# A decoder trunk's expert stage: the order of the paired experts' products and the units at which their small steps run

## The diff under test

For each pair and block the order of the units becomes big gate, big up, small out of the block before, small gate, small up, big out of this block. Before it was big gate, big out of the block before, big up, small gate, small out of the block before, small up. The units of the turns, of the selection matrices' turns (`SEL_AT`), the scatters and the drains move with it, and the first block's turns use banks 2 and 3 as the others do. The last big job's second scatter gets bank 2.

```diff
@@ -84,15 +84,17 @@
 
     LAST = len(BLOCK_UNITS) - 1
     STREAM, START = [], {}
-    for phase in range(JOBS * (LAST + 1)):
-        pair, b, j = phase // (2 * (LAST + 1)), phase // 2 % (LAST + 1), 2 * (phase // (2 * (LAST + 1))) + phase % 2
-        START[j, b] = len(STREAM)
-        if phase == JOBS * (LAST + 1) - 1:
-            STREAM += units_of(j, "gate", b) + units_of(j, "up", b) + units_of(j - 1, "out", b)
-            STREAM += units_of(j, "out", b - 1) + units_of(j, "out", b)
-        else:
-            before_out = [] if j < 2 and b == 0 else units_of(j, "out", b - 1) if b else units_of(j - 2, "out", LAST)
-            STREAM += units_of(j, "gate", b) + before_out + units_of(j, "up", b)
+    for pair in range(JOBS // 2):
+        for b in range(LAST + 1):
+            big, small = 2 * pair, 2 * pair + 1
+            end = pair == JOBS // 2 - 1 and b == LAST
+            START[big, b] = len(STREAM)
+            small_out = units_of(small, "out", b - 1) if b else units_of(small - 2, "out", LAST) if pair else []
+            STREAM += units_of(big, "gate", b) + units_of(big, "up", b) + small_out[:2 if end else None]
+            START[small, b] = len(STREAM)
+            STREAM += units_of(small, "gate", b) + units_of(small, "up", b) + units_of(big, "out", b)
+            if end:
+                STREAM += small_out[2:] + units_of(small, "out", b)
     END = {(j, part, b): n for n, (j, part, b, q) in enumerate(STREAM)}
     assert len(STREAM) == len(set(STREAM)) == JOBS * JOB_UNITS
 
@@ -101,22 +103,23 @@
     BIG_HALVES = [(j, b, half) for j, b in BIG_BLOCKS for half in range(BLOCK_UNITS[b] // 2)]
     SILU_AT = {END[j, "gate", b] + half: (j, b, half) for j, b, half in BIG_HALVES}
     MUL_AT = {END[j, "up", b] + half: (j, b, half) for j, b, half in BIG_HALVES}
-    TURN_AT = {END[j, "up", b] + 2 + half: (j, b, half) for j, b, half in BIG_HALVES}
-    LO_AT = {END[j, "up", b] + 3 + half: (j, b, half) for j, b, half in BIG_HALVES}
+    TURN_AT = {END[j, "up", b] + 1 + 2 * half: (j, b, half) for j, b, half in BIG_HALVES}
+    LO_AT = {END[j, "up", b] + 2 + 2 * half: (j, b, half) for j, b, half in BIG_HALVES}
     GATE_AT = {END[j, "gate", b]: (j, b) for j, b in SMALL_BLOCKS}
     GATE_TURN_AT = {END[j, "gate", b] + 2: (j, b) for j, b in SMALL_BLOCKS}
     UP_AT = {END[j, "up", b]: (j, b) for j, b in SMALL_BLOCKS}
     UP_TURN_AT = {END[j, "up", b] + 1: (j, b) for j, b in SMALL_BLOCKS}
     SMALL_MUL_AT = {END[j, "up", b] + 2: (j, b) for j, b in SMALL_BLOCKS}
-    SMALL_HI_AT = {END[j, "up", b] + 3: (j, b) for j, b in SMALL_BLOCKS}
-    SMALL_LO_AT = {END[j, "up", b] + 5: (j, b) for j, b in SMALL_BLOCKS}
+    SMALL_HI_AT = {END[j, "up", b] + 2: (j, b) for j, b in SMALL_BLOCKS}
+    SMALL_LO_AT = {END[j, "up", b] + 3: (j, b) for j, b in SMALL_BLOCKS}
     GATHER_AT = {START[j, b] + i: (pair, k) for pair in range(1, JOBS // 2)
                  for k, (j, b, i) in enumerate([(2 * pair - 2, 1, 5), (2 * pair - 2, 1, 7), (2 * pair - 2, 1, 9),
                                                 (2 * pair - 1, 1, 5), (2 * pair - 1, 1, 7), (2 * pair - 1, 1, 9),
                                                 (2 * pair - 2, 2, 5), (2 * pair - 2, 2, 7)])}
-    SEL_AT = {START[j - j % 2, 2] + 1 + 3 * (j % 2): j for j in range(JOBS)}
-    Y_AT = {END[j, "out", LAST]: j for j in range(JOBS - 1)}
-    SCATTER_AT = {END[j, "out", LAST] + (4 + 4 * t if j < JOBS - 2 else 3 + 3 * t): (j, t) for j in range(JOBS - 1) for t in range(T)}
+    SEL_AT = {END[j - j % 2 + 1, "up", 1] + 2 + 2 * (j % 2): j for j in range(JOBS)}
+    Y_AT = {END[j, "out", LAST] + j % 2: j for j in range(JOBS - 1)}
+    SCATTER_AT = {END[j, "out", LAST] + (4 + 4 * t if SMALL[j] else 3 + 3 * t): (j, t) for j in range(JOBS - 2) for t in range(T)}
+    SCATTER_AT.update({END[JOBS - 2, "out", LAST] + 3 + t: (JOBS - 2, t) for t in range(T)})
     ADD_AT = {n + 1: jt for n, jt in SCATTER_AT.items()}
     FIRST_GATHER = 5
     assert len(GATHER_AT) == KD * (JOBS // 2 - 1) and max(ADD_AT) == len(STREAM) and max(SMALL_LO_AT) < len(STREAM)
@@ -474,9 +477,11 @@
 
         def turn_bank(j, b, half):
 
-            if j == 0 and b == 0:
-                return 4 + half
             return 3 if b == LAST else 2 + half
+
+        def scatter_bank(j, t):
+
+            return 2 if j == JOBS - 2 and t == 1 else 4 + 2 * (j % 2)
 
         def sel_of(j):
             return sel[:, j // 2 % 2, :, j % 2 * P:(j % 2 + 1) * P]
@@ -1457,7 +1462,7 @@
                     j, t = ADD_AT[n]
                     at = 1 + POSITION[j]
                     dve.wait_ge(h_scaled, T)
-                    add_scattered(T * j, t, gate_of[:, t, at:at + 1], at=4 + 2 * (j % 2))
+                    add_scattered(T * j, t, gate_of[:, t, at:at + 1], at=scatter_bank(j, t))
                 big_drains(n)
                 small_drains(n)
                 moe_lo(n + MSPLIT)
@@ -1953,7 +1958,7 @@
                     elif gathered_by(START[j, b]):
                         pe.wait_ge(small_copied, gathered_by(START[j, b]))
                 if q == 0 and part == "up":
-                    if b == LAST or j == 1 and b == 0:
+                    if b == LAST:
                         pe.wait_ge(big_mul, halves(j, b))
                     else:
                         pe.wait_ge(big_lo, halves(j, b))
@@ -2021,9 +2026,9 @@
                     j, t = SCATTER_AT[n]
                     pe.wait_ge(selT_ready, j + 1)
                     pe.wait_ge(y_lo_done, 2 * j + 2)
-                    if t == 1:
+                    if t == 1 and j < JOBS - 2:
                         pe.wait_ge(summed, T * j + 1)
-                    scatter(t, selT[j % 2], y_hi[j // 2 % 2], y_lo[j // 2 % 2], 4 + 2 * (j % 2))
+                    scatter(t, selT[j % 2], y_hi[j // 2 % 2], y_lo[j // 2 % 2], scatter_bank(j, t))
                 if n in SEL_AT:
                     j = SEL_AT[n]
                     if SMALL[j]:
```

## The program it belongs to

```python
def swiglu(x, w_in, w_out):
    gate, up = jnp.split(x @ w_in, 2, axis=-1)
    return (jax.nn.silu(gate) * up) @ w_out

def moe_swiglu(x, router, w_in, w_out):
    xt = x.reshape(B * T, D)
    top_v, top_i = lax.top_k((xt @ router).astype(jnp.float32), MOE_TOP_K)
    top_w = jax.nn.softmax(top_v, axis=-1)
    gates = jnp.sum(jax.nn.one_hot(top_i, N_EXPERTS) * top_w[..., None], axis=1)
    out = jnp.zeros_like(xt)
    for e in range(N_EXPERTS):
        out = out + gates[:, e:e + 1] * swiglu(xt, w_in[e], w_out[e])
    return out
```

## Where the time went without the edit

| what | value |
|---|---|
| median of three runs | 1430.3 us |
| the profiled execution | 1427.71 us, span 1426.0 us |
| busy over the span | PE 98%, VectorE 79%, ScalarE 67%, GpSimd 4% |
| granted TensorE clock, mean | 0.995 |
| HBM read | 444.63 MB, 313 GB/s over the span |
| DMA in the slices of the expert stage (from about 535 us) | 372 to 421 GB/s in every slice but the last |

### One profiled run, no edit

One profiled execution on the slowest core, in us unless ns is written; L12 is line 12 of the kernel. 1 busy time (PEld: TensorE's weight loads), 2 busy tenths in 40 slices (PEclk: granted clock), 3 DMA queues, 4 the chain that ended last, 5 costly groups with the idle time before them and its releaser, 6 DMA issues.

```text
span 1426.0 us, 18557 instructions
## 1 busy us (share of the span) xinstructions
PE 1392.5 (98%) x7394; PEld 1182.6 (83%) x7394; DVE 1132.3 (79%) x791; ACT 959.8 (67%) x798; POOL 55.2 (4%) x64
## 2 busy tenths in 40 slices
PE   9999999999999999999999999999999999999995
PEld 9987789999979888888788788788788788787784
DVE  4456655454465678998999998999988999999996
ACT  5334544433454458797888797888787887787874
POOL 1002200000000003002000002000000000000000
PEclk9999999999999999999999999999999999999998
DMA  9654546555554329999999999999999999999990
GB/s 358 233 172 151 199 157 213 198 178 178 195 188 155 141 89 387 420 395 405 400 419 420 385 378 418 386 418 420 394 372 419 390 417 420 392 399 421 416 406 32
DMA packets 158743, 446.89 MB, mean 313 GB/s; under 512 B 7088, under 2 KB 46000, under 8 KB 158656
## 3 DMA queue, kind: packets, MB, share of 16 engines
q1 hardware_dynamic: 156832, 439.38, 80.5%
q0 software_dynamic: 1824, 6.33, 1.3%
HBM read 444.63 MB, written 1.05 MB: 313 GB/s over the span
## 4 chain that ended last, share of the span: by engine, by line
PE 68%; DVE 25%; issue 3%; ACT 3%; POOL 0%; DVEq 0%; ACTq 0%; POOLq 0%
PE ps L1504 20%; PE ps L1506 20%; PE ps L1505 20%; DVE wlo L1032 13%; DVE wlo_more L1032 6%; ACT whi L876 2%; PE ps L1980 2%; DVE gT_lo L1032 1%; DVE act L1400 1%; PE ps L1841 1%; DVE h L1391 1%; PE ps L1942 1%; PE ps L1943 1%; PE ps L1550 1%; DVE wlo L418 1%
## 5 line engine op out<-in xcount | busy, mean ns | idle before, releaser
L1032 DVE TENSOR_TENSOR wlo<-raw,whi 128x2048 fp32r<-128x2048 f32 (+1 forms) x214 | 479.1, 2259 | 33.5 <-ACT whi L876 32.8
L876 ACT ACTIVATE whi<-raw 128x2048 fp32r<-128x2048 f32 x208 | 395.7, 1918 | 107.4 <-PE ps L1506 100.7
L418 DVE TENSOR_TENSOR wlo<-raw,whi 128x2048 fp32r<-128x2048 f32 x80 | 183.6, 2294 | 155.3 <-ACT whi L411 155.3
L411 ACT ACTIVATE whi<-raw 128x2048 fp32r<-128x2048 f32 x82 | 156.8, 1912 | 153.2 <-PE ps L1506 149.7
L1504 PE MATMUL ps<-xT_hi,whi 128*128 128x256 f32 x576 | 163.3, 284 | 0.0
L1506 PE MATMUL ps<-xT_hi,wlo 128*128 128x256 f32 x576 | 163.0, 283 | 0.0
L1505 PE MATMUL ps<-xT_lo,whi 128*128 128x256 f32 x576 | 163.0, 283 | 0.0
L1504 PE MATMUL ps<-whi,xg_big 128*128 128x512 f32 x336 | 135.1, 402 | 3.4 <-DVE wlo L1032 3.4
L1942 PE MATMUL ps<-whi,xg_small 128*128 128x512 f32 x336 | 135.0, 402 | 2.7 <-DVE wlo L1032 1.8
L1506 PE MATMUL ps<-whi,xg_big 128*128 128x512 f32 x336 | 132.0, 393 | 0.0
L1505 PE MATMUL ps<-wlo,xg_big 128*128 128x512 f32 x336 | 131.5, 391 | 0.0
(11 more groups left out here) (269 smaller groups left out, 2686.5 us busy)
## 6 DMA issues: line engine op xcount, KB each, us to landing
raw<-in_moe_w_in SPq DMA_DIRECT2D x168, 1024.0 KB, 8.6
raw<-in_moe_w_out SPq DMA_DIRECT2D x84, 1024.0 KB, 7.8
more_raw<-in_moe_w_in SPq DMA_DIRECT2D x56, 1024.0 KB, 8.4
more_raw<-in_moe_w_out SPq DMA_DIRECT2D x28, 1024.0 KB, 8.2
raw<-in_ret_w_in SPq DMA_DIRECT2D x23, 1024.0 KB, 7.1
raw<-in_ffn_w_in SPq DMA_DIRECT2D x22, 1024.0 KB, 4.9
raw<-in_ffn_w_out SPq DMA_DIRECT2D x11, 1024.0 KB, 4.9
raw<-in_ret_w_out SPq DMA_DIRECT2D x8, 1024.0 KB, 4.9
```

Source lines behind the costliest of these rows:

```text
L411: nc.scalar.activation(whi[:, u % SPLIT, :], src, ACT.Copy).then_inc(hi_done, 1)
L418: nc.vector.tensor_tensor(wlo[:, u % SPLIT, :], src, whi[:, u % SPLIT, :].bitcast(F32), ALU.subtract).then_inc(lo_done, 1)
L876: nc.scalar.activation(moe_split(n)[0], moe_raw(n), ACT.Copy).then_inc(hi_done, 1)
L1032: return nc.vector.tensor_tensor(dst, src, hi.bitcast(F32), ALU.subtract)
```

## Expected

TensorE was taken to limit the big units and VectorE the small ones, 62.36 us a round. Additions 3.8 us less, late gate turn 2.2 and first block with closing scatter 1 more: -0.6, leaving 1429.7; predicted 1429 us, range 1421 to 1438.

## Timing with the edit

Slower: a run takes 0.82% more time than it did.

The kernel after takes 1441.63 us in the median (1438.57 to 1442.85), the kernel before, run beside it, 1429.36 us. The ratio is 1.0082 with a 95% interval of 1.0066 to 1.0098: slower by 0.8%, about 12 us. The profiled execution of after took 1438.57 us, its span is 1436.8 us.

A forecast was written before the change was run, and what follows sets the result against it.

The forecast's parts named there:

- The first block's turns and the closing scatter: First block's turns and the scatter at the kernel's end: a cost put at 1 us for both together.
- the distances between a product and its drain: Expert stage's unit order: the change leaves these distances mostly at the same eight units, so the round keeps its length.
- The small gate's turn comes late, but most of it is absorbed: Late small phase: the 1.73 us turn is mostly absorbed, costing 0.2 us in each of some eleven rounds, 2.2 us.
- The rival that the prediction named: Small gate's late turn absorbed nowhere: 1.73 us in eleven rounds, 19 us, 1449 us; slower by over 0.5% had chance 0.21.
- The big job's additions leave the small phase: Two additions of scattered results move to the big phase, one small-job addition moves back: 1.28 us less per pair, 3.8 us.
- The round keeps its length but for side steps: Expert stage: big and small units still alternate, no work goes away, so the 62.36 us round of 24 units should stay.

## Review

### Why the prediction was wrong

It forecast no measurable change, 1429 us (1421 to 1438); the kernel became 0.8% slower, 1441.63 us. It saw both places where the time went, and gave both the wrong size.

**The main cause** is two new delays. In the first block the small job's up writes banks 2 and 3, which now hold the big job's turned values until VectorE has read them, and it waited 4.0 us for that; with the first block's turns put back into banks 4 and 5 the kernel took 1434.57 us instead of 1441.63. And the turn of the small gate's rows, which now comes two units before the end of the small phase, lies on the path in every round: with half of that turn left out as well the kernel took 1427.5 us, and with the whole turn but the small job's order put back, and the gathers of tokens moved out of the way, 1430.42 us, level with the kernel before (ratio 1.0007, 0.9983 to 1.0032).

In what follows a mark is the turn of the small job's up rows, which comes once in each round of 24 units. In the profiles the first mark came 5.95 us later than before, and from the first mark to the last, eight rounds and three stretches of 36 units on, it took 6.22 us more.

**The first block's turns and the closing scatter, put at 1 us together.** This step failed by the most. The prediction had said that the distances between a product and its drain are mostly the same eight units. In the first block they are not: there is no second projection yet to stand between, so only the four units of the small gate lie between the big up and the small up. TensorE wants the second half of the turned values gone for the fifth unit after the big up, but in VectorE's order their reading stands behind the subtraction for the seventh. It starts at 567.41 us, and TensorE's first small up product at 568.15:

```profile
563.01 2.28 DVE L1037 TENSOR_TENSOR wlo<-raw,whi 128x2048 fp32r<-128x2048 f32 x1
565.21 2.28 DVE L1037 TENSOR_TENSOR wlo<-more_raw,whi 128x2048 fp32r<-128x2048 f32 x1
567.41 0.68 DVE L1037 TENSOR_TENSOR gT_lo<-ps,gT_hi 128x512 fp32r<-128x512 f32 x1
568.01 2.28 DVE L1037 TENSOR_TENSOR wlo_more<-more_raw,whi_more 128x2048 fp32r<-128x2048 f32 x1
573.58 4.49 DVE L1037 TENSOR_TENSOR wlo<-raw,whi 128x2048 fp32r<-128x2048 f32 x2 [3.29 <-ACT whi L881]
```

The next unit needs a split buffer that TensorE had not yet freed, so VectorE stood in its turn (3.29 us, waiting for ScalarE, which waited 4.50 us for TensorE): the delay was handed on to the engine that limits the small phases. TensorE came out of the wait at the lower of its two clock levels. The granted clock was 0.89 and 0.83 in the two stretches of 6 us around it and 1.00 in the ones before and behind, and a product took 0.43 us in the chain (1.2 GHz) where it takes 0.23 at the upper level, 2.4 GHz, some 1.4 us over seven products. The Trainium skill, TensorE: Matmul & The Clock Gate, section "What's actually happening", says that the clock follows how busy the engine has recently been; the trace agrees, as TensorE was busy only 1.99 of the 6 us from 564 to 570 us, in which the wait lies and at whose end the lower clock stands. A wait is not the only way there: in the kernels before and after alike products also took 0.43 us at about 549 to 552 us (granted clock 0.86 from 540 to 552 us), with TensorE busy 12.00 of the 12 us. The first mark moved by 5.95 us in all. At the other end of the kernel, from the last mark on, after took 1.37 us less than before (67.37 against 68.74). That the new closing order saves this is not shown: with the same closing order it was 67.67, 68.52 and 69.01 us in three other runs, and in the longest of them many of the last products ran at the lower clock (0.43 us each).

**The small gate's turn comes late, but most of it is absorbed, put at 0.2 us a round.** Right place, three times too small: the five rounds away from the scattered results grew by 0.59 to 0.67 us. The prediction gave no reason why most of the turn should be absorbed. One could be that the first big product behind the small phase has to wait for VectorE anyway, but the chain shows that this no longer holds. In one round of after it leaves VectorE four small units before the phase ends, and then runs through TensorE alone:

```profile
1071.95 2.21 DVE wlo L1037
...
1074.30 0.47 PE ps L1947
...
1078.53 1.73 PE ps L1985 x16
1080.26 0.48 PE ps L1846 x4
...
1087.58 1.73 PE ps L1985 x16
```

The same place of the kernel before stays on VectorE up to the first big product, with the gate's turn long done in the middle of the small phase:

```profile
1063.60 6.60 DVE wlo L1032 x3
1070.20 2.20 DVE wlo_more L1032
1072.40 2.21 DVE wlo L1032
...
1074.75 0.47 PE ps L1504
...
1077.75 1.73 PE ps L1980 x16
```

Halving the late turn, with nothing else changed, took a round from 63.06 to 62.43 us, where it had been 62.38 before. So of 1.73 us some 1.1 are absorbed in such a round and 0.6 are not. Where gathers of tokens follow directly behind the turn, in three rounds, halving it gave 0.86 to 0.92 us, all of the 0.89 that was left out. The rival that the prediction named, 19 us by a turn absorbed nowhere, was too large, since most rounds do absorb a part. The Trainium skill, PSUM — Partial Sum Buffer, section "Engine vs sequencer instructions", says that matmuls start and complete in program order; the trace agrees, as in this chain the work behind the turn starts where the turn ends (1078.53 and 1.73 us make 1080.26) and waits for no other engine.

**The big job's additions leave the small phase, put at 3.8 us less.** They did leave the chain: before, the big job's two stand on it, 1.28 and 1.20 us at 770.56 and 782.44 us, and in after neither does. Little of that came back as time. From the mark ahead of the scatters to the second mark behind them (60 units) the kernel became longer in all three places, in the first from 157.22 us (857.89 - 700.67) to 158.21 (866.12 - 707.91). Late turns of the small gate lie in these units as well; with half of each left out, and the first block's banks put back, the three stretches were 0.64, 0.64 and 0.30 us shorter than before. So the additions and all else that moved there were worth some 1.6 us, an estimate from that run, and not 3.8. One thing that stands against them in after, and not in the waits of before, is TensorE's wait for the small job's `y_lo` ahead of its first scatter:

```profile
PE ps L1881 <- DVE y_lo L1037: 3.2, 3, 1.1
```

That this wait took the rest was not tried. The sums agree: five rounds away from the scatters +3.15, three stretches of 36 units with the scatters +4.08, and the three rounds behind these -1.01 make the +6.22 us from the first mark to the last. The three rounds became shorter because the small job's second scatter, four products of 0.23 us, now stands ahead of the mark (799.35 us, mark 803.13) and not behind it (804.38, mark 794.55).

**The round keeps its length but for side steps.** The frame held, the side steps did not. The twelve big and twelve small units still alternate, and the big job's new order costs nothing that shows, since the kernel that keeps it is level with the kernel before. TensorE's new waits for VectorE's product ahead of the big job's turns (9.7 us of its weight loads over 14 turns, 3.7 us of its products) cost nothing either: with the turns a unit later the kernel took 1441.89 us and the rounds were 63.0 us as before that edit.

### What to carry to other kernels

Where two engines take turns as the limit, a small step is free where its engine has a lead and costs where the lead is used up; mark the stretch in the trace where the chain changes engines and keep extra work of the engine that takes over out of it. When a common case is made to hold everywhere by dropping a special case, look at the first and last passes, where the units that usually stand between two steps do not exist. A sum of waits says little by itself: here the waits for VectorE's product, 9.7 us on weight loads, cost nothing, and one wait of 4.0 us cost 6. To learn what a small step costs, leave half of it out: that showed 7 us here, where the difference from the kernel before mixed the step with what the change gave back.

### What the runs showed that was not expected

One wait of 4.0 us on TensorE cost 5.9 us up to the next mark, some 1.4 us of it through the lower clock behind it; the buffers that ran full are the likely way for the rest. And a transfer through a shared PSUM bank is dear without distance: with a gather right before the gate that writes the same bank, six places cost 13.0 us of waiting, up to 2.4 us each, and the kernel went up to 1452.36 us; with the gathers at least two units away those waits were gone.
